# Encoder layer with a routed mixture of experts on eight cores: weight slots and weight casts moved into the router stage, 23 stored chunks for 19, and another division of the last LayerNorm among the engines

### What is the reference?

```python
def reference(x, ...):
    h = layer_norm(x, emb_ln_g, emb_ln_b)
    proj = h @ w_in                                   # D = 1024
    attn_out = mla_attention(...)                     # 8 heads, bidirectional softmax
    conv_out = conformer_conv(...)
    mix = concat([attn_out, conv_out]) @ w_o
    h = layer_norm(ALPHA * h + mix, ln1_g, ln1_b)
    # expert choice: 16 experts, each takes the 256 of 2048 tokens it scores highest
    affinity = softmax(h @ w_router)
    gates, idx = top_k(affinity.T, 256)
    xg = h[idx]
    y = (silu(xg @ w_gate) * (xg @ w_up)) @ w_down    # 1024 -> 2048 -> 1024
    moe = scatter_add(y * gates, idx)
    return layer_norm(ALPHA * h + moe, ln2_g, ln2_b)
```

### What was edited?

`PRE` holds 23 chunks for 19. Of their casts 18 are issued in stages 0 to 3 (19 before), four in stage 5 and one in stage 6. Slots 1 and 2 are laid over tiles of stage 5, so that chunks 1 and 2 can be loaded in it, once the tiles under them have been stored. The last five tiles of x and the stores of `moe_acc` move from the sync engine's queue to Pool's; VectorE needs those five tiles from its second step on and no longer in its first. The last LayerNorm keeps all 16 tiles, writes in place, has no Pool, takes a third of the statistics on VectorE and two thirds on ScalarE, and its gain and bias are loaded ahead, during the last expert.

```diff
-PRE = [c for c in range(7, E * NCH) if c % 3 == 1]
+PRE = [c for c in range(8, E * NCH) if c % 5 in (1, 3)]
+NC0, NC2, NC3 = 8, 11, 18
...
-        cast_chunks(e, 13, len(PRE))
+        cast_chunks(e, NC2 + 2, NC3)
...
-    def sp_s5(e):
-        gate(e, end_s3)
-        for t in range(NXE, NT):
-            e.dma_start(out=xs[t][:], in_=x_d[...]).then_inc(ld_row[t - NR1], 16)
-        for t in range(NT):
-            e.wait_ge(pool_r, 2 * t + 2)
-            e.dma_start(out=macc[...], in_=xs[t][:]).then_inc(st_macc, 16)
+    wgu.append(ar.over("wgu", [128, 2, 8, FG], BF16, xs[0:4]))
+    wgu.append(ar.over("wgu", [128, 2, 8, FG], BF16, xs[7:11]))
+    wdb.append(ar.over("wdb", [128, FPC, D], BF16, xs[4:6]))
+    wdb.append(ar.over("wdb", [128, FPC, D], BF16, [attn_tok]))
...
     def pool_s5(e):
         gate(e, end_s3)
         e.memset(o32[:], 1.0 / 32.0).then_inc(pool_o32, 1)
+        for t in range(NXE, NT):
+            e.dma_start(out=xs[t][:], in_=x_d[...]).then_inc(ld_xl, 16)
         load_chunk(e, 0)
+        cast_chunks(e, NC3, NC3 + 1)
         for t in range(NT):
...
             e.tensor_tensor(out=xs[t][:], in0=xs[t][:], in1=b1[:], op=ALU.add).then_inc(pool_r, 1)
+            e.wait_ge(pool_r, 2 * t + 2)
+            e.dma_start(out=macc[...], in_=xs[t][:]).then_inc(store_sem(t), 16)
+            if t == 1:
+                cast_chunks(e, NC3 + 1, NC3 + 2)
+            if t == 5:
+                e.wait_ge(st_ma, 16 * 4)
+                load_up(e, 1)
+            if t == 7:
+                e.wait_ge(st_mb, 16 * 2)
+                load_down(e, 1)
+                cast_chunks(e, NC3 + 2, NC3 + 3)
+            if t == 9:
+                e.wait_ge(pe_at, 8)
+                load_down(e, 2)
+            if t == 11:
+                cast_chunks(e, NC3 + 3, NC3 + 4)
+            if t == 12:
+                e.wait_ge(st_mc, 16 * 4)
+                load_up(e, 2)
...
     # dve_s5, step w
-                if t < NT - NXE:
-                    scaled_x(e, NXE + t)
...
+            if w % 2 == 1 and w // 2 < NT - NXE:
+                scaled_x(e, NXE + w // 2)
...
     def pool_s6(e):
-        for c in range(1, NWB):
+        for c in range(3, NWB):
             load_chunk(e, c)
+        cast_chunks(e, NC3 + 4, len(PRE))
...
     # sp_s7, behind the last load of a stored chunk
+        e.wait_ge(pe_ga, 8 * (E - 1))
+        e.dma_start(out=gb2[:, 0, :], in_=g2_d).then_inc(ld_g2, 16)
+        e.dma_start(out=gb2[:, 1, :], in_=b2_d).then_inc(ld_g2, 16)
...
     # act_s8, tile t: on_dve(t) is t % 3 == 0; rstd by Ln and Exp for every tile
+                e.activation(out=sq[0][:], in_=rt[t][:], func=AF.Identity, accum_out=T["mv"][:, 0:1]).then_inc(act_dms, 1)
+                e.activation(out=T["nm"][:], in_=T["mv"][:, 0:1], func=AF.Copy, scale=-1.0 / D).then_inc(act_dms, 1)
+                e.activation(out=sq[1][:], in_=rt[t][:], func=AF.Square, bias=T["nm"][:], scale=1.0, accum_out=T["mv"][:, 1:2]).then_inc(act_dms, 1)
...
     # dve_s8: bn_stats for on_dve(t) alone; then for every tile
+                    e.scalar_tensor_tensor(out=rt[t][:], in0=rt[t][:], scalar=..., in1=gb2[:, 0, :], op0=ALU.subtract, op1=ALU.mult).then_inc(dve_ug, 1)
+                e.scalar_tensor_tensor(out=rt[t][:], in0=rt[t][:], scalar=lnD[t]["rs"][:], in1=gb2[:, 1, :], op0=ALU.mult, op1=ALU.add).then_inc(dve_ot, 1)
```

More of the change, by code:

```diff
@@ L69, in release, with over @@
             self.pending.append(self.live.pop(id(t)))
+    def over(self, name, shape, dtype, tiles):
+        spans = sorted(self.live.pop(id(t)) for t in tiles)
+        for (a0, a1), (b0, b1) in zip(spans, spans[1:]):
+            assert a1 == b0
+        lo, hi = spans[0][0], spans[-1][1]
+        nbytes = 2 if dtype == BF16 else 4
+        for d_ in shape[1:]:
+            nbytes *= d_
+        assert lo + nbytes <= hi
+        if lo + nbytes < hi:
+            self.pending.append((lo + nbytes, hi))
+        self.n += 1
+        t = self.nc.alloc_sbuf_tensor_at("%s_%d" % (name, self.n), list(shape), dtype, offset=lo)
+        self.live[id(t)] = (lo, lo + nbytes)
+        return t
     def flush(self):
@@ L301, in pool_s0 @@
         e.dma_start(out=wl[:, :, 0:672], in_=w_in_d.rearrange("(k p) f -> p k f", p=128)[:, :, 0:672]).then_inc(ld_wl, 16)
-        cast_chunks(e, 0, 8)
+        cast_chunks(e, 0, NC0)
     def dve_s0(e):
@@ L626, in pool_s2 @@
             e.memset(qT[q * 32:(q + 1) * 32, h0::4, :], 0.0).then_inc(pool_qz, 1)
-        cast_chunks(e, 8, 11)
+        cast_chunks(e, NC0, NC2)
         e.wait_ge(pool_qz, 4)
@@ L911, in build @@
     ld_xe = [sem("ld_xe%d" % i) for i in range(3)]
+    ld_xl = sem("ld_xlate")
     dve_p5 = sem("dve_prep5")
@@ L964, in pool_s3 @@
             if t % 4 == 3:
-                cast_chunks(e, 11 + t // 4, 12 + t // 4)
-        cast_chunks(e, 13, len(PRE))
+                cast_chunks(e, NC2 + t // 4, NC2 + 1 + t // 4)
+        cast_chunks(e, NC2 + 2, NC3)
     def act_s3(e):
@@ L979, in scaled_x @@
         else:
-            e.wait_ge(ld_row[t - NR1], row_loads((NR1,), t - NR1) + 16)
+            e.wait_ge(ld_xl, 16 * (NT - NXE))
         e.tensor_scalar(out=xs[t][:], in0=xs[t][:], scalar1=rsA[:, t:t + 1], scalar2=nmA[:, t:t + 1], op0=ALU.mult, op1=ALU.add).then_inc(dve_xn, 1)
@@ L1039, in build @@
     st_macc = sem("st_macc")
+    st_ma = sem("st_macc_0to3")
+    st_mb = sem("st_macc_4to5")
+    st_mc = sem("st_macc_7to10")
     pool_o32 = sem("pool_o32")
@@ L1076, in load_chunk, with store_sem @@
         load_down(e, c)
-    def sp_s5(e):
-        gate(e, end_s3)
-        for t in range(NXE, NT):
-            e.dma_start(out=xs[t][:], in_=x_d[t * 128:(t + 1) * 128, :]).then_inc(ld_row[t - NR1], 16)
-        for t in range(NT):
-            e.wait_ge(pool_r, 2 * t + 2)
-            e.dma_start(out=macc[t * 128:(t + 1) * 128, :], in_=xs[t][:]).then_inc(st_macc, 16)
+    wgu.append(ar.over("wgu", [128, 2, 8, FG], BF16, xs[0:4]))
+    wgu.append(ar.over("wgu", [128, 2, 8, FG], BF16, xs[7:11]))
+    wdb.append(ar.over("wdb", [128, FPC, D], BF16, xs[4:6]))
+    wdb.append(ar.over("wdb", [128, FPC, D], BF16, [attn_tok]))
+    def store_sem(t):
+        return st_ma if t < 4 else st_mb if t < 6 else st_mc if 7 <= t < 11 else st_macc
     def pool_s5(e):
@@ L1088, in pool_s5 @@
         e.memset(o32[:], 1.0 / 32.0).then_inc(pool_o32, 1)
+        for t in range(NXE, NT):
+            e.dma_start(out=xs[t][:], in_=x_d[t * 128:(t + 1) * 128, :]).then_inc(ld_xl, 16)
         load_chunk(e, 0)
+        cast_chunks(e, NC3, NC3 + 1)
         e.wait_ge(dve_p5, 6)
@@ L1096, in pool_s5 @@
             e.tensor_tensor(out=xs[t][:], in0=xs[t][:], in1=b1[:], op=ALU.add).then_inc(pool_r, 1)
+            e.wait_ge(pool_r, 2 * t + 2)
+            e.dma_start(out=macc[t * 128:(t + 1) * 128, :], in_=xs[t][:]).then_inc(store_sem(t), 16)
+            if t == 1:
[15 more added lines that the diff above has]
+                load_up(e, 2)
     def pe_s5(e):
@@ L1250, in dve_s5 @@
                 e.tensor_scalar(out=nmx[p][:], in0=smx[p][:], scalar1=-1.0, scalar2=None, op0=ALU.mult).then_inc(dve_ng, 1)
-    end_s5 = [(dve_aff, NT), (act_se, NT), (pe_lb, NT), (pool_r, 2 * NT), (st_macc, 16 * NT)]
-    ar.release(rsA, nmA, attn_tok, *attnT, convT, wo, wr, wrg, g0, g1, b1, bcol, bhl, o32, *xs, *h1T, *lgT, *smx, *nmx, *ssum, *srec, *sex)
+    end_s5 = [(dve_aff, NT), (act_se, NT), (pe_lb, NT), (pool_r, 2 * NT), (st_ma, 16 * 4), (st_mb, 16 * 2), (st_mc, 16 * 4), (st_macc, 16 * 6)]
+    ar.release(rsA, nmA, *attnT, convT, wo, wr, wrg, g0, g1, b1, bcol, bhl, o32, xs[6], *xs[11:], *h1T, *lgT, *smx, *nmx, *ssum, *srec, *sex)
     ln_free(lnC)
     ar.flush()
-    wgu = wgu + [ar.alloc("wgu", [128, 2, 8, FG], BF16) for _ in range(NWB - 1)]
-    wdb = wdb + [ar.alloc("wdb", [128, FPC, D], BF16) for _ in range(NWB - 1)]
+    wgu = wgu + [ar.alloc("wgu", [128, 2, 8, FG], BF16) for _ in range(3, NWB)]
+    wdb = wdb + [ar.alloc("wdb", [128, FPC, D], BF16) for _ in range(3, NWB)]
     A8 = ar.alloc("A8", [128, 256], F32)
@@ L1524, in dve_s7 @@
                 slot_index(x + 1)
+    gb2 = ar.over("gb2", [128, 2, D], F32, [Pm[0]])
+    ld_g2 = sem("ld_g2")
     def sp_s7(e):
@@ L1548, in build @@
     end_s7 = [(scat, 16 * 2 * E), (dve_ix, 3 * E), (dve_at, NT * E), (act_y, 2 * E), (pe_d, NT * E)]
-    ar.release(h1b, *Pm, *gate_w, *gi, *idxf, *idxi, xgT, *yg, *sa, *actT, *wgu, *wdb, posm, ahl, aff, g1pk, b1pk)
+    ar.release(h1b, Pm[1], *gate_w, *gi, *idxf, *idxi, xgT, *yg, *sa, *actT, *wgu, *wdb, posm, ahl, aff, g1pk, b1pk)
     ar.flush()
[L1553 to L1556, removed]
@@ L1557, in build @@
-    ot = [ar.alloc("ot", [128, D], F32) for _ in range(NR7)]
-    lnD = ln_tiles("lnD", NR7)
-    ld_g2 = sem("ld_g2")
+    rt = [ar.alloc("rt", [128, D], F32) for _ in range(NT)]
+    sq = [ar.alloc("sq", [128, D], F32) for _ in range(2)]
+    lnD = ln_tiles("lnD", NT)
     ld_rt = ld_row
-    st_out = [sem("st_out%d" % i) for i in range(NR7)]
+    st_out = sem("st_out")
```

(64 more changed lines are left out.)

### What did one profiled run look like?

How to read it: one execution, slowest core, us unless ns; L and a number is a source line. 1 busy time by engine, 2 the same in 40 slices (tenths; PEclk the granted TensorE clock), 3 DMA queues, 4 the chain that set the end, 5 groups by cost and what they waited for, 6 DMA issues and landing times.

```text
span 2089.3 us, 32679 instructions; the slowest of 8 cores (2057.3 to 2089.3 us)
## 1 busy us (share of the span) xinstructions
PE 1605.2 (77%) x12506; PEld 1067.3 (51%) x12506; DVE 611.2 (29%) x1492; ACT 702.4 (34%) x1017; POOL 284.4 (14%) x261
## 2 busy tenths in 40 slices
PE   3999768788775487279997989788978987898820
PEld 2444323355443244157775776566656765675710
DVE  6530157413221555531121111111111111112038
ACT  2513346799784255012221222122112211121223
POOL 0101230200000155201101110111011101000015
PEclk9999879999998699679998999899999999998965
DMA  8899999999999511789999999999999999999856
GB/s 187 178 110 111 110 111 109 113 196 133 110 109 114 112 52 71 125 138 195 193 213 183 196 196 217 181 193 195 210 186 195 195 203 192 196 196 199 140 137 227
DMA packets 45736, 335.73 MB, mean 161 GB/s; under 512 B 7008, under 2 KB 8416, under 8 KB 27376
## 3 DMA queue, kind: packets, MB, share of 16 engines
q0 software_dynamic: 25376, 231.62, 75.2%
q1 hardware_dynamic: 20208, 102.01, 15.3%
HBM read 504.86 MB, written 93.32 MB: 286 GB/s over the span
## 4 chain that ended last, share of the span: by engine, by line
PE 61%; ACT 12%; DVE 9%; issue 8%; another core or an unknown queue 5%; DMA 3%; POOL 1%; DVEq 0%; ACTq 0%; SPq 0%; POOLq 0%
PE ps L1435 12%; PE ps L1437 11%; PE ps L1416 11%; PE ps L1452 10%; ACT ptb L974 8%; PE ps L499 5%; DMA xs<-x 2%; PE ps L1117 1%; PE ps L440 1%; PE ps L442 1%; PE ps L938 1%; PE ps L640 1%; DVE junk L1318 1%; PE ps L1134 1%
## 5 line engine op out<-in xcount | busy, mean ns | idle before, releaser
L1520 DVE TENSOR_TENSOR actT<-ps,sa 128x256 bf16<-128x256 f32 x256 | 108.8, 425 | 884.3 <-ACT sa L1480 862.5
L1435 PE MATMUL ps<-xgT,wgu 128*128 128x256 bf16 x2048 | 281.1, 283 | 108.7 <-DMA wgu<-w_gu 91.7
L1480 ACT ACTIVATE sa<-ps 128x256 f32<-128x256 f32 x256 | 98.1, 383 | 692.5 <-PE ps L1437 692.4
L1435 PEld LDWEIGHTS ps<-xgT,wgu 128*128 128x128 bf16 x2048 | 204.3, 101 | 192.7 <-issue 125.8
L1452 PE MATMUL ps<-wdb,actT 128*128 128x512 bf16 x1024 | 268.2, 388 | 17.3 <-DMA wdb<-w_down 17.3
L1437 PE MATMUL ps<-xgT,wgu 128*128 128x256 bf16 x2048 | 279.6, 282 | 0.0
L974 ACT ACTIVATE ptb<-ps 128x1536 bf16<-128x1536 f32 x171 | 231.4, 1515 | 25.9 <-PE ps L938 25.6
L1416 PE MATMUL ps<-Pm,h1b 128*128 128x256 bf16 x2048 | 228.0, 274 | 0.0
L1437 PEld LDWEIGHTS ps<-xgT,wgu 128*128 128x128 bf16 x2048 | 207.4, 101 | 30.5
L1416 PEld LDWEIGHTS ps<-Pm,h1b 128*128 128x128 bf16 x2048 | 201.2, 98 | 27.3
L938 PE MATMUL ps<-qT,kT 128*128 128x512 bf16 x512 | 143.2, 388 | 38.8 <-ACT ptb L974 28.2
(11 more groups left out here) (221 smaller groups left out, 1547.9 us busy)
## 6 DMA issues: line engine op xcount, KB each, us to landing
wgu<-w_gu POOLq DMA_DIRECT2D x45, 2048.0 KB, 61.8
wdb<-w_down POOLq DMA_DIRECT2D x45, 1024.0 KB, 69.8
w_gu_bf<-w_gu POOLq DMA_DIRECT2D x19, 2048.0 KB, 111.3
wgu<-w_gu_bf SPq DMA_DIRECT2D x19, 2048.0 KB, 21.5
w_down_bf<-w_down POOLq DMA_DIRECT2D x19, 1024.0 KB, 120.3
wdb<-w_down_bf SPq DMA_DIRECT2D x19, 1024.0 KB, 32.9
xt<-x SPq DMA_DIRECT2D x16, 512.0 KB, 7.9
moe_acc<-xs SPq DMA_DIRECT2D x16, 512.0 KB, 2.7
```

The costliest lines, as they stand in the source:

```text
L1435: e.matmul(gb[:, 0:CAP], lhsT=wgu[s][:, 0, k, j * 128:(j + 1) * 128], rhs=xgT[:, k, :], start=(k == 0), stop=(k == 7))
L1480: e.activation(out=sa[ft % 2][:], in_=bank(4 + ft % 2)[:, 0:CAP], func=AF.Silu).then_inc(act_sa, 1)
L1520: e.tensor_tensor(out=actT[n % 4][:], in0=bank(4 + ft % 2)[:, CAP:2 * CAP], in1=sa[ft % 2][:], op=ALU.mult).then_inc(dve_at, 1)
```

### How fast was the old version?

| what | value |
|---|---|
| time, median of 3 runs | 2077.82 us |
| the profiled execution, its own time | 2090.32 us |
| its span on the slowest core (core 7) | 2089.3 us |
| spans of the eight cores | 2057.3 to 2089.3 us |
| TensorE busy | 1605.2 us, 77% |
| VectorE (DVE), ScalarE (ACT), GpSimd (POOL) busy | 29%, 34%, 14% |
| Pool's DMA queue, whole span | 231.62 MB, 75.2% of the 16 DMA engines' time |
| the sync engine's DMA queue, whole span | 102.01 MB, 15.3% |
| DMA engines' busy share, 1300 to 1990 us (experts) | 0.99, at 190 GB/s |
| TensorE waiting for a down chunk, 620 to 2000 us | 17.3 us in 7 waits |
| last store of `moe_acc` begins / experts' first gather begins / last matmul ends | 849.51 / 906.84 / about 1996.4 us |
| longest chain, share of the span | PE 61%, ACT 12%, DVE 9%, issue 8% |

### Did it help?

The kernel now needs 1.3% less time.

The changed kernel takes 2052.69 us (median of 4 runs, 2050.53 to 2058.28) against 2079.74 us of the kernel before on the same chip: 27 us less by the medians, with a ratio of 0.9873, 95% interval 0.985 to 0.9896. On each chip some executions were over 1.5% slower than the fastest of their kernel, or had a lowered clock on one half of the chip, and the ratios and all times in the experiments leave these out, while 2079.74 us has one of them in it (2113.17 us; without it the median is 2077.82 us, 25 us above the change). The profiled executions are further apart (slowest cores 2050.6 us after, 2089.3 before), because the profiled execution of before, 2090.32 us, was 12 us above the median of its kernel.

A forecast was written before the change was run, and what follows sets the result against it. The prediction took the experts to be bound by DMA, with engines busy 0.99 of the time. Its terms, -40 + 10 - 14 = -44 us, gave 2034 us, 8 times in 10 between 2005 and 2062.

The forecast's parts named there:

- I count 10 us lost: Stage 5: stores queue behind casts, transfers together about 207 us, so it ends at 860 us against 852; 10 us lost.
- The computation would end 35 us sooner: Stage 5: VectorE's 33.60 us wait for x falls away, so the computation could end some 35 us sooner.
- about 40 us: Experts: four more stored chunks, 9 us each on the sync queue instead of 19 converted, remove about 40 us.
- The last norm, 14 us: Last LayerNorm: 3.0 us per tile instead of 3.84 saves 13 us, earlier gain and bias 1 or 2.
- The strongest way to the other side: Casts and stores stall Pool at tiles 5 and 12; stage 5 ends 50 us later, experts gain only 20: 2090 us.

### Why was the prediction right, and its gain 17 us too large?

The change was forecast at 44 us less, 2034 us, between 2005 and 2062; it came to 27 us less, 2052.69 us.

**The main cause of the measured gain** is the shorter tail: of the 33.6 us between the mean spans of the two profiled executions it makes 20.4. The time from the last matmul to the end fell from 90.6 to 70.2 us (means of the cores, same chip), and it was 70.9 us on another chip when the new norm alone was put into the kernel before, which then ran in 0.9926 of its time. The other 13 us are the rest of large and opposite terms. With 19 stored chunks for 23 and everything else as in the change, the search of the top tokens began 26.4 us sooner than in the kernel with only the new norm, since VectorE no longer waits 33.6 us for a tile of x at the beginning of stage 5 (it now waits 5.84 us, for a matmul): one cast less stands ahead of the tiles of x, and it asks for them a step later. Against that, the four added casts, with chunks 1 and 2 loaded in stage 5 (the early slots), made the stages up to the search 34.4 us longer and the experts 27.8 us shorter (the change against the change without both, same chip): by these two profiled executions they lost about 7 us more than they brought. Without those casts the kernel ran in 0.981 (0.977 to 0.985, with early slots) or 0.983 (0.980 to 0.986, without them) of the time of before, the change in 0.987 (0.985 to 0.990). So a loss is seen, just, where the early slots stay; where they go too it isn't clear of noise.

**Stage 5, "I count 10 us lost": right, and for the stated reason as far as the DMA engines go.** The sum of its transfers, 207 us, gave 860 us for the end; stage 6 opened at 865.5 us on the slowest core, and the search began 11.2 us later on the mean of the cores. The prediction held that the stage ends with the last store and that the transfers' total sets that moment. The DMA was busy 0.97 of 212 us, which is 206 us, and a store took 34.2 us to land for 2.7. With the stores on a queue of their own they took 40.2 us, and the search still began 40.5 us later than with 19 stored chunks on the same chip, so the order within Pool's queue isn't the cause. The order of Pool's own work is part of the path: it waits for stores to land before it may load chunks 1 and 2 over their tiles, 50.3 us before chunk 2 in that last kernel. Whether the stage would end sooner with the casts but without these two loads stays open.

**The computation would end 35 us sooner: the right wait, some 9 us too much.** With 19 stored chunks, where the stage is free of the casts, the search begins 26.4 us sooner than with the new norm alone; the wait of 33.6 us shrank to 5.84 us, by 27.8. The prediction then let this gain be hidden behind the stores. It did not draw the conclusion: a cast costs 29 us of transfer there and a stored chunk saves 10 us later, so the casts pay only as far as the DMA would otherwise be idle. Of the 116 us of the four casts most fell into idle time, but with the two early loads they lengthened the stage by 34.4 us.

**The experts, "about 40 us": the step that was mis-sized.** It came to 25.5 us. The term took the whole saving of DMA time, four times the 10 us between a converting load and a stored one, for a saving on the path, and it took that path to be TensorE's waits for chunks. These fell by only 12.3 us (102.0 to 89.7); another 12.7 us came from TensorE's busy time (945.4 to 932.7 us for the same matmuls), which the prediction didn't have. In the change the last chunk of all is a stored one; it comes by the sync engine's queue and lands before chunk 62, so TensorE waits last for chunk 62 and has still two chunks to compute: 22.8 to 25.5 us from that wait to the last matmul, where it was 12.3 to 14.7 us. With 23 other chunks, so that chunk 63 is converted on the way again, this stretch was 12.3 to 15.0 us on seven cores and the experts took 8.9 us less. Against the kernel with 19 chunks and no early slots on the same chip they then took 36.7 us less, 9.2 us for each added chunk. So the price was near right, and about 9 us of it were lost by the choice of the chunks, most likely by the one at the end: the other positions changed with it, and two cores of the change on that chip were as slow without a late wait.

**The last norm, 14 us: too small, it was 20.** Its steady pace was forecast at 3.0 us per tile and is 2.89, since the passes of 1.28 us begin 1.20 us apart; 16 tiles give 15 us for 13. Of the other 5 us some 3.5 come from gain and bias, which no longer stand ahead of the first tiles: on the slowest cores the first statistics begin 5.2 us after the sync engine issues the first load of the stage (1997.42 after 1992.24), where it was 8.7 us (2018.17 after 2009.48). The rest isn't taken apart; the stage of Pool that is gone at the end may be it.

**The strongest way to the other side** was that casts and stores hold each other up and stage 5 ends 50 us later. They did hold each other up: Pool waited 19.7 us before chunk 1 and 25.1 us before chunk 2, with tiles ready behind both, and 27.1 us for the last store. But the computation gains some 26 us by the wait that went away, so that the stage ended 11 us later and not 50. The experts' 25.5 us were nearer to its 20 than to the 40 of the forecast.

The four terms as they came out on chip 1, +11.2 for the start of the search, +1.1 up to the first gather, -25.5 for the experts and -20.4 for the tail, give -33.6, the difference of the mean spans. The median moved by 27; the profiled execution of before was a long one. The total is nearer to the forecast than its terms, and that is luck: the tail gave 6 us more than its term and the experts 15 us less.

### What carries over to other kernels?

When the DMA engines bound a later stage, work moved into an earlier one costs the early stage its full transfer time once the gap there is filled. So compare the cost where it goes with the saving where it comes from: some 29 us against 9 us here for a chunk, which pays only in idle time. Before a gap is filled, ask what else the same change does to it: a wait that goes away shortens the gap. In a stage that is bound by loads, look which load is waited for last and how much computation stands behind it: here 24 us instead of 14. An engine that must see a store land before it goes on makes the store's delay its own, on whatever queue the store runs.

### What did the runs show of the hardware?

A store of 512 KB lands in 2.7 to 3.1 us when the DMA engines are mostly idle and in 34.2 us (Pool's queue) or 40.2 us (the sync engine's) when converting memory-to-memory transfers and weight loads keep them busy; the second queue gave no priority. The last store of the stage took 27.1 us (Pool's queue) and 6.0 us (the sync engine's). VectorE's float32 passes over 128x1024 with two tensors and a scalar per row take 1.28 us and begin 1.20 us apart in a row. ScalarE's summing pass over 128x1024 takes 1.04 us and its squaring pass 1.15 us, each with 0.19 us for reading the accumulator; with three more small operations per tile, on two tiles of three, it kept pace with VectorE. A conversion from memory to memory moved at 105 to 114 GB/s in attention, where the casts of 3.15 MB landed some 29 us apart.
